# Centring of the first norm shared by two engines, gate products between the index scores, and another bank for one transpose

## The diff under test

POOL centres only chunks 0 to 3. DVE centres chunks 4 to 7 itself, each behind the product of chunk k - 4, with the mean read from bank 6 in PSUM. POOL clears its two buffers after the residual and the own columns. PE does `gate_pair(1, 0)` and `gate_pair(1, 1)` between the second and the third index score. The compressed probabilities are turned in columns 128 to 255 of bank 5. The turn of item 0 waits for `cs_max` instead of `cs_read`, and the values of the second pair, which read `cmp_t`, wait for `cs_read`. No instruction is added or dropped: four subtractions move from POOL to DVE.

```diff
+POOL_CHUNKS = 4
@@ POOL
             pool.wait_ge(mean_ready, 1)
-            for k in range(DC):
+            for k in range(POOL_CHUNKS):
                 tt(xa[:, k, :], xa[:, k, :], tmp[2][:, :], ALU.subtract).then_inc(centred, 1)
-            pool.wait_ge(units_done, U[("kv", "small")])
-            for t in range(2):
-                nc.gpsimd.memset(cmp_in[t][:, :, :, :], 0.0).then_inc(cmp_zeroed, 1)
...
             tt(us[:, :, :], u_hi[:, :, OWN].bitcast(F32), u_lo[:, :, OWN].bitcast(F32), ALU.add).then_inc(us_ready, 1)
+            pool.wait_ge(units_done, U[("kv", "small")])
+            for t in range(2):
+                nc.gpsimd.memset(cmp_in[t][:, :, :, :], 0.0).then_inc(cmp_zeroed, 1)
@@ PE, index scores
                 else:
+                    if h == 2:
+                        gate_pair(1, 0)
+                        gate_pair(1, 1)
                     pe.wait_ge(relu_done, h - 1)
                 mm(bank[h % 2][:T, :], q_i[rows, h // 2, :], ki2[rows, :], start=True, stop=True).then_inc(logits_done, 1)
-            gate_pair(1, 0)
-            gate_pair(1, 1)
@@ PE, turns and values
                 elif i == 0:
                     pe.wait_ge(hid_ready, 1)
-                    pe.wait_ge(cs_read, 1)
+                    pe.wait_ge(cs_max, 1)
...
+                if p == 1:
+                    pe.wait_ge(cs_read, 1)
...
-                    nc.tensor.transpose(bank[3][:, P:2 * P], cmp_p[:, :, :].rearrange("p a i -> p (a i)"), ident).then_inc(cs_turned, 1)
+                    nc.tensor.transpose(bank[5][:, P:2 * P], cmp_p[:, :, :].rearrange("p a i -> p (a i)"), ident).then_inc(cs_turned, 1)
@@ ACT
-                    copy(cmp_t[:, :], bank[3][:, P:2 * P]).then_inc(cs_read, 1)
+                    copy(cmp_t[:, :], bank[5][:, P:2 * P]).then_inc(cs_read, 1)
@@ DVE, first norm
+            def centre(k):
+                tt(xa[:, k, :], xa[:, k, :], bank[6][:, :], ALU.subtract).then_inc(centred_here, 1)
             for k in range(DC):
                 if k == CUT_AT:
                     ahead(U[("out", 2, DC - 1)])
-                dve.wait_ge(centred, k + 1)
+                if k < POOL_CHUNKS:
+                    dve.wait_ge(centred, k + 1)
+                else:
+                    dve.wait_ge(centred_here, k + 1 - POOL_CHUNKS)
                 tt(xa[:, k, :], xa[:, k, :], tmp[3][:, :], ALU.mult).then_inc(t_ready, 1)
+                if k + POOL_CHUNKS < DC:
+                    centre(k + POOL_CHUNKS)
                 if k >= 2:
                     input_lo(1, k - 2)
```

## What the kernel has to compute

```python
f1 = swiglu(modulate(x, sh1, sc1), ffn1_w_in, ffn1_w_out)        # width 2816
x = layer_norm(ALPHA * x + 0.5 * g1 * f1, ln1_g, ln1_b)           # the "first norm"
h = modulate(x, sh2, sc2) @ w_mix_in
qa, kv_lat, qi, ki, wi, qb, kv6, gb, gm = split(h)
ya = dsa_mixer(...)   # index scores sum_h wi * relu(qi . ki), top 128 keys, attention over them
yb = nsa_mixer(...)   # compressed, selected-block and window attention, gated by gb and added
merged = sigmoid(gm_a) * (ya @ w_br_a) + sigmoid(gm_b) * (yb @ w_br_b)
x = layer_norm(ALPHA * x + g2 * (merged @ w_mix_out), ln2_g, ln2_b)
x = layer_norm(ALPHA * x + 0.5 * g3 * swiglu(modulate(x, sh3, sc3), ...), ln3_g, ln3_b)
```

## Where the time went without the edit

| what | us |
|---|---|
| median of 3 runs | 620.55 |
| all three | 618.9, 620.55, 697.91 |
| the profiled execution, its own time | 616.47 |
| its span on the slowest core | 614.0 |
| spans of the 8 cores | 608.2 to 614.0 |

### One profiled run, no edit

One profiled execution on the slowest core, in us unless ns is written; L12 is line 12 of the kernel. 1 busy time (PEld: TensorE's weight loads), 2 busy tenths in 40 slices (PEclk: granted clock), 3 DMA queues, 4 the chain that ended last, 5 costly groups with the idle time before them and its releaser, 6 DMA issues.

```text
span 614.0 us, 7047 instructions; the slowest of 8 cores (608.2 to 614.0 us)
## 1 busy us (share of the span) xinstructions
PE 571.6 (93%) x2731; PEld 403.9 (66%) x2731; DVE 337.1 (55%) x526; ACT 206.8 (34%) x319; POOL 42.6 (7%) x46
## 2 busy tenths in 40 slices
PE   3998999999999999999999999389989989999995
PEld 1876788888888888888888878177535636443431
DVE  3767545655565666556657377775769574220002
ACT  3344553212232223221233234557334266241110
POOL 0000000000000000000000000644640000000000
PEclk9999999999999999999999999779979999999998
DMA  7989944855764665666577333308749999999993
GB/s 196 356 289 315 335 173 167 241 171 211 239 217 162 247 237 193 245 223 199 196 239 241 102 106 135 137 18 293 234 124 310 320 335 330 319 337 342 305 340 112
DMA packets 40069, 142.63 MB, mean 232 GB/s; under 512 B 4578, under 2 KB 4834, under 8 KB 40036
## 3 DMA queue, kind: packets, MB, share of 16 engines
q1 hardware_dynamic: 40036, 142.18, 69.6%
HBM read 141.90 MB, written 0.26 MB: 232 GB/s over the span
## 4 chain that ended last, share of the span: by engine, by line
PE 80%; DMA 5%; DVE 5%; ACT 2%; issue 1%; DVEq 0%; ACTq 0%
PE bank L522 19%; PE bank L524 18%; PE bank L523 18%; PE bank L545 13%; DMA raw<-stream 3%; DMA ada<-w_ada_t 2%; PE bank L688 1%; PE bank L759 1%; PE bank L777 1%; PE bank L738 1%; PE bank L616 1%; DVE xa L1347 1%; PE bank L814 1%; PE bank L617 1%; PE bank L618 1%
## 5 line engine op out<-in xcount | busy, mean ns | idle before, releaser
L1200 DVE TENSOR_TENSOR w_lo<-raw,w_hi 128x1024 fp32r<-128x1024 f32 x71 | 86.8, 1225 | 122.1 <-ACT w_hi L896 122.0
L896 ACT ACTIVATE w_hi<-raw 128x1024 fp32r<-128x1024 f32 x75 | 79.1, 1057 | 186.4 <-PE bank L524 173.5
L522 PE MATMUL bank<-u_hi,w_hi 128*128 128x512 f32 x336 | 131.4, 391 | 0.7 <-ACT tmp L952 0.7
L523 PE MATMUL bank<-u_lo,w_hi 128*128 128x512 f32 x336 | 130.8, 389 | 0.0
L524 PE MATMUL bank<-u_hi,w_lo 128*128 128x512 f32 x336 | 130.7, 389 | 0.0
L1223 DVE SCALAR_TENSOR_TENSOR ada<-ada,c_act 128x1024 f32<-128x1024 f32 x72 | 86.5, 1219 | 7.6 <-ACT c_act L943 7.0
L522 PEld LDWEIGHTS bank<-u_hi,w_hi 128*128 128x128 f32 x336 | 63.1, 188 | 17.7 <-issue 3.6
L524 PEld LDWEIGHTS bank<-u_hi,w_lo 128*128 128x128 f32 x336 | 63.1, 188 | 13.2
L523 PEld LDWEIGHTS bank<-u_lo,w_hi 128*128 128x128 f32 x336 | 63.1, 188 | 13.0
L522 PE MATMUL bank<-h_hi,w_hi 128*128 128x512 f32 x176 | 69.1, 393 | 1.2 <-DVE h_lo L1280 1.1
L523 PE MATMUL bank<-h_lo,w_hi 128*128 128x512 f32 x176 | 68.5, 389 | 0.0
(11 more groups left out here) (265 smaller groups left out, 630.1 us busy)
## 6 DMA issues: line engine op xcount, KB each, us to landing
raw<-stream SPq DMA_DIRECT2D x127, 512.0 KB, 8.3
ada<-w_ada_t SPq DMA_DIRECT2D x72, 512.0 KB, 5.7
raw_inputs<-stream SPq DMA_DIRECT2D x20, 512.0 KB, 16.8
raw_xa<-stream SPq DMA_DIRECT2D x16, 512.0 KB, 14.0
raw_hidden<-stream SPq DMA_DIRECT2D x12, 512.0 KB, 13.9
raw_sources<-stream SPq DMA_DIRECT2D x8, 512.0 KB, 18.1
raw_tmp<-stream SPq DMA_DIRECT2D x8, 512.0 KB, 15.8
xa<-x_t SPq DMA_DIRECT2D x8, 256.0 KB, 11.3
```

What stands on the lines that cost most here:

```text
L522: mm(psum[:, :], hi[:, w], x_hi[:, k, :], start=k == 0, stop=False)
L523: mm(psum[:, :], hi[:, w], x_lo[:, k, :], start=False, stop=False)
L896: return nc.scalar.activation(to, of, ACT.Copy, scale=scale)
L1200: tt(lo[:, :], raw[SLOT[u]][:, :], hi[:, :].bitcast(F32), ALU.subtract).then_inc(lo_ready, 1)
```

## Expected

The prediction took the DMA weight stream to bound the kernel, its end following the last landing. Norm 1.4 plus stream 6.2 gave 7.6 us off the median 620.55, so 613.0, with 610.0 to 617.0 for 8 in 10.

## Measured

The edit saved 1.2% of the run time.

The changed kernel runs at 0.9884 [0.9843, 0.9925] of the kernel before, which is 7.2 us less on the 619.5 that the kernel before took in the runs beside it (the mean of 618.9, 618.95 and 620.55), and puts it at 612.3. Of its four executions two took 611.5 and 612.62; in the other two (672.29 and 689.31) the cores of one die were granted a clock of 0.81 to 0.88, and they are left out, as is the 697.91 of before. The profiled execution took 611.5, against 616.47 before; its span is 609.5 on the slowest core, against 614.0.

A forecast was written before the change was run, and what follows sets the result against it.

The forecast's parts named there:

- What bounds: Weight stream behind the index scores: the DMA stream bounds the kernel, and the span ends 9.3 us after the last landing.
- Norm, start of PE: First norm: DVE's products no longer run beside POOL's reads, so the first `u_lo` and PE's start come 1.88 us earlier.
- Norm, worth at the pair's end: End of the first norm's pair: 1.4 us gained, from 1.88 less a 0.4 stop, depending on when PE's clock returns.
- Norm, the upper bound: End of the first norm's pair: 2.3 us gained if PE's clock comes back earlier, as on core 4.
- Gate pairs: Index scores: PE no longer stands, so `vs` starts 6.3 us earlier and unit 103 is issued 7.2 earlier.
- The stream: Loads from unit 103 on: the end moves 6.2 us earlier, between 6.0 and 7.2, as the queue nearly empties before 108.
- The turn: Turn of the compressed probabilities: PE's wait of 2.7 shrinks to about 1.1, with gain 0 at the end.
- The norm gives nothing: Rival at the norm pair's end: late clock and late second chunk, only the stream's 6.2 counts, 614.4; chance 0.12.
- no difference: Rival at unit 103's issue: something else holds the unit, 620.5 or the best run's 618.9; chance 0.04.
- slower by the clock: Rival at the norm's second chunk: the stop keeps PE's clock at the lower level, 2.4 us slower, 623; chance 0.04.
- The stream gives it back: Rival between units 108 and 117: the stream empties more than once, half of 6.2 is left, 616.0; chance 0.12.
- The stream stops being the bound: Rival for the stretch behind 490: the turn's 1.6 counts as well, gaining 9.2 us, 611.3; chance 0.10.

The follow-up runs named there:

- Short loads: Changed kernel with units 150 to 153 of the weight stream loading only a sixteenth of their columns: 1.7 us less than the changed kernel on cores 0 to 3.
- double turns: Changed kernel with the transposes of attention items 0 to 5 done twice: 1.1 us more than the changed kernel on cores 0 to 3; third chip, ratio 0.9893.
- the six kernels of the table: Kernel before; changed kernel; kernel before with the norm's edits, the moved gate pairs or the bank 5 turn alone; changed kernel with four gate pairs ahead of `vs`.
- gates only: Kernel before with only the two gate pairs moved between the index scores: 610.62, ratio 0.9912 [0.9898, 0.9927].
- turn only: Kernel before with only the compressed probabilities turned in bank 5 and the two waits moved: 615.89, ratio 0.9999 [0.9988, 1.001].
- the second look: Changed kernel run again, unedited, on a second chip: 7.2 us less than the kernel before on cores 0 to 3.

## Review

### Why the prediction was right, and where it was off

- **What bounds.** The span ends 9.2 to 9.5 behind the last landing on every core of both profiles. Short loads and double turns show the stream as the bound and PE 1 to 3 us behind it. The step was right where the clock is full, with a margin of no more than that.
- **Norm, start of PE.** Forecast 1.88, measured 1.99 on all eight cores. POOL was done before DVE's first product, and all of DVE's took 0.68 or 0.69. The step of 0.62 was 0.60. One reading behind it was off: that three products beside POOL "would have had to take" 5.9 by the lock, and so the lock did not hold. On core 2 the first product started at 394.21, when only 0.72 of POOL's instruction was left, so the lock gives 0.72 + 0.68 + 2 x (1.26 + 0.68) = 5.3. The trace's 4.61 is less by some 0.13 at each of five hand-overs: the engines do take turns. The sum did not hang on this.
- **Norm, worth at the pair's end: mis-sized.** Forecast 1.4; measured 2.5 [1.7, 3.4] alone. Two terms failed. The stop at the second chunk was booked at -0.4. It took 0.67 and cost nothing where the clock came back early, as moving the weight part showed. And the clock was taken to come back as late as before, but came back sooner: the stretch at the lower level around the norm was 13.7 on five cores before and on one after, 10.2 on the others. Over the six kernels of the table it was 13.7 on 17 of 24 cores without the norm's edits (before, gates only, turn only) and on 5 of 24 with them. The pair's 48th matmul started 1.65 earlier behind the reciprocal (19.39 to 17.74).
- **Norm, the upper bound.** The 2.3 "as on core 4" failed as well: where the clock was back early the pair already hung on the last `u_lo`, which came 1.5 earlier (16.99 to 15.52 behind the reciprocal; forecast 1.3). The cores that had been early gained 1.1 to 1.4, the late ones 1.1 to 2.5. The slowest core sets the time, and before it was one of the late ones (cores 0, 2 and 5), which fits a gain of the slowest above the mean. What lies between the 1.65 and the 2.1 to 2.5 is not shown. The stand at the index scores was 0.3 shorter, but that is no evidence: the turn-only kernel, the same as before up to there, has 8.3 against 9.1.
- **Gate pairs.** Unit 103 was forecast 8 to 9 earlier with the norm's part and came 7.1 earlier in the mean, 9.3 on core 2. The 6.3 for PE at `vs` was worked out on core 2, where the clock was low nearly throughout; in the mean over the cores it is 5.3 (31.7 to 26.4 from the first score to `w1`). The mechanism was right, the size taken from one core too large.
- **The stream.** Forecast 6.2, measured 5.4 [4.5, 6.3] alone, which holds the forecast only just. The near-empty queue ahead of unit 108 is there, and 0.8 to 0.9 is lost at it, as worked out. The prediction named a DMA share well under 1 between 450 and 480 as a sign of being wrong: from 456 to 462 the eight cores of the changed kernel have 0.66 to 0.85, and that is this loss and no more. The smaller gain fits the issue's shift, taken as the slowest core's 7.2; in gates only it was 6.3.
- **The turn.** Forecast 0, measured 0.9999 [0.9988, 1.001], with 1.67 gained on PE and given back in waits for the stream. The fall of the clock near 497 that went with it was not foreseen.
- **The sum.** 1.4 + 6.2 = 7.6 against 7.2 [4.6, 9.7], and 2.5 + 5.4 = 7.9 for the parts alone. Two terms were off by 1.1 and -0.8 and nearly cancelled: that the sum fits so well is in part luck.
- **The rivals.** "The norm gives nothing", "no difference" and "slower by the clock" fell: the clock came back earlier, not later. "The stream gives it back" looked right in the first profile (4.3 of 7.1 arrived) but it left 3.1 for the gate pairs, where alone they gave 4.5 to 6.3, and the stream took 147.5 in the second look; that puts it aside. "The stream stops being the bound" is wrong at the full clock and right on a chip that grants 0.89, where the last matmul ends 7.9 behind the last landing. The 9.7 there suits its 9.2, but does not tell it from 7.6.

Open: why the stream needed 150.5 instead of 147.7 in the first profile of the changed kernel. 1.9 of the 2.8 are lost before unit 117 lands (31.3 against 29.4 from the issue of 103). From 490 to 590 the eight cores average 327.5 GB/s, against 329.8 before and 331.5 in the changed kernel on the second chip, all at a share of 1.00. No run here tells apart what slows it. Open too is what four gate pairs ahead of `vs` would do beside the changed kernel at the full clock.

None of the versions tried beats the changed kernel.

### What to carry to other kernels

Find what the last landing waits for, follow its stream back to the place where it stood still, and move the work that frees its buffers ahead of the wait there: reordering two pairs alone gave 5.4 us, the largest part of the gain. Then size each edit on all the cores and not on the slowest alone, and work out the next bound, since PE time that is hidden at the full clock counted when the clock was lower (2.6 of 3.6, against 0.9). The turn should count there too, but was not run alone at that clock. When you read a rate, end the stretch ahead of the last landing. Where two engines slow each other, as DVE and POOL did here, take one operand from PSUM or let the slower one finish first; the changed kernel does both.

### What the runs showed of the hardware

- Three chips ran the same kernel before at 616, 629 and 659 us. On the third the mean granted clock of the changed kernel's profile was 0.886 to 0.900 on all eight cores, in stretches at 0.81, neither of the two levels; the ratio still held there (0.9852).
- Beside a POOL subtraction that reads SBUF, a product with both operands in SBUF took 1.15 to 1.75 and ended 0.54 or 0.55 behind POOL's instruction; alone it took 0.68. With one operand in PSUM the same operation took 0.67 beside POOL. POOL's own instruction took 1.27, or 1.72 when a product was under way.
- After a restart the stream ran at 236 to 296 GB/s for some 18 us, at a DMA share of 0.84 to 1.00 (core 2 of the changed kernel), against 328 at a share of 1.00 from 490 on. From 450 to 456 it was 265 at a share of 1.00, so a share near 1 is no sign of the full rate.
